# Three elementwise jobs of a chunked scan move from ScalarE to GpSimd and VectorE

## The chip, the cores and the metric

One Trainium2 chip, one core. The time is the device time of one launch in microseconds; the kernel before takes 3613.74 us (median of 3 runs, 3609.18 to 3615.75). A core has TensorE (PE, its weight loads are listed as PEld), VectorE (DVE), ScalarE (ACT), GpSimd (POOL) and SyncE (SP, which here only issues DMAs). Each engine works through its own queue in order; semaphores tie the queues together.

## The reference, cut to what matters

An encoder layer over 3072 tokens (2048 sample, 1024 prompt) of width 1024: an input projection, two mixers, an output projection with layer norm, and a mixture of 16 experts. The change lies in one mixer, a bidirectional state-space scan over chunks of 128 tokens with 8 heads of 64 channels:

```
a_cum = cumsum(dt * a)                       # inside a chunk, per head
decay = exp(where(lower, a_cum[i] - a_cum[j], -inf))
y_diag = einsum((C_i . B_j) * decay, x * dt)
y_off  = einsum(C_i, h_in) * exp(a_cum)
y = (y_fwd + y_bwd + x * d_skip) * silu(z)
y = y * rsqrt(mean(y * y) + eps) * norm_w
```

## The kernel before, in words

`scan_forward` (L683) treats the 24 chunks of 128 tokens one after the other; the backward states stand ready in `h_back` from the stage before it. It is a block with one program for each engine, chunks 0 and 1 written out, chunks 2 to 23 in a loop of two chunks a turn. The programs differ in which chunk a job belongs to, so that one chunk's end lies beside the next one's start. In the turn of chunk m each queue holds, in this order:

- SP (`load`, L726 to L736): the rows and channels of m after `self_mm`, then z of m after `summed`.
- POOL (`prepare`, L750): `sums_b` (the 128x1024 mask `ge` times the dt*a of the backward heads) after `seg_mm` of m-1; `xw` and `skip` (128x512 each) when the rows are there; then `find_root` of m-2 (L768, L770), two instructions on one column that turn the sum of squares into 1/sqrt.
- PE: `start` (the matmuls of `seg` from `sums_f` and `sums_b`, L792 and L793, then the states, then `cb`), `within` of m-1 (L826, L829) after `summed` of m-2, `enter` of m (L817).
- ACT: `exps` of m (two 128x512 exponentials from the banks, L852), then the masks of m+1, each as 8 instructions of 128x128, one for each head, with the head's column as scale: `sums_f` (L883), `weight_f` (L865), `weight_b` (L868); then `squares` of m-1 (L859), which sums y*y, and `scale` of m-2 (L874), which multiplies y by the root; then the store of y by a DMA on ACT's own queue (L877).
- DVE: `begin` of m, seven instructions: `held` (L918), `weight` = `weight_f` + `weight_b` (L923), `h_fore` (L927), `decay` (L930), `off` (L933), `mix` (L938), `off_b` (L943); then y of m-1 (L950), `off` += `off_b` (L954), and y of m-1 times z (`gate`, L959).

Sources matter in what follows. L918, L923, L930, L954 and L959 read both inputs from SBUF; L927, L933, L938, L943 and L950 read one of the two from a PSUM bank ("bank" in the rows).

Of the kernel before, what the change touches and what calls it, by code (L numbers as in the profile page):

```python
# [682 lines left out]
def scan_forward(nc, C, S, xb, bc, zs, d_skip, y_ssd):  # L683
# [3 lines left out]
    with ExitStack() as ctx:  # L687
# [11 lines left out]
        d_here, cleared, masked, masked_f, expd, skipped, xw_ready, rooted, squared = (  # L699
            S(n) for n in ("d_here", "cleared", "masked", "masked_f", "expd", "skipped", "xw_ready", "rooted", "squared"))  # L700
# [23 lines left out]
        with nc.Block() as block:  # L724
            @block.sync
            def _(sp):  # L726
# [10 lines left out]

                load(0, 0, later=False)
# [3 lines left out]
                def chunk(m, j):  # L742
                    load(m, j)
                chunks(sp, chunk)
                for j in range(2):
                    sp.wait_ge(stored[j], 16 * NT // 2)

            @block.gpsimd
            def _(pool):
                def prepare(m, j):  # L750
                    pool.wait_ge(seg_mm, m)
                    pool.nop(nofuse=True)
                    pool.tensor_tensor(sums_b[:], tri(C.ge), wide(C.adt[:, one(m), bwd], P), ALU.mult).then_inc(masked, 1)
                    pool.wait_ge(rows_here[j], m // 2 * 16 + 16)
                    pool.nop(nofuse=True)
                    if later(m):
# [5 lines left out]
                                       d[:].unsqueeze(2).to_broadcast([P, HEADS, HD]), ALU.mult).then_inc(skipped, 1)  # L762

# [20 lines left out]
            def _(pe):  # L784
                def start(m, j):

                    pe.wait_ge(expd, m * 2)
                    pe.wait_ge(masked, m + 1)
                    pe.wait_ge(masked_f, m + 1)
# [57 lines left out]
            def _(act):  # L847
# [13 lines left out]
                def weights(m):  # L861
# [5 lines left out]
                    for h in range(HEADS):  # L867
                        put = act.activation(weight_b[:, h, :], C.ge[:], ACT.Copy, scale=flat(C.dt[:, one(m), HEADS + h:HEADS + h + 1]))  # L868
                    put.then_inc(weight_b_made, 1)

                def scale(m, j):
                    act.wait_ge(rooted, (m + 1) * 2)
                    act.nop(nofuse=True)
                    act.activation(y[:, j, :], y[:, j, :], ACT.Copy, scale=root[:, j:j + 1]).then_inc(normed, 1)  # L874
                    act.wait_ge(normed, m + 1)
                    act.nop(nofuse=True)
                    act.dma_start(y_ssd[piece(m), :], y[:, j, :]).then_inc(stored[j], 16)  # L877

                def sums_fore(m):
                    act.wait_ge(seg_mm, m)  # L880
                    act.nop(nofuse=True)
                    for h in range(HEADS):
                        put = act.activation(sums_f[:, h, :], C.le[:], ACT.Copy, scale=flat(C.adt[:, one(m), h:h + 1]))  # L883
                    put.then_inc(masked_f, 1)

                sums_fore(0)
                weights(0)
                exps(0)
                sums_fore(1)
                weights(1)  # L890
                exps(1)
                sums_fore(2)
                weights(2)
                squares(0, 0)

                def chunk(m, j):
                    exps(m)
                    sums_fore(m + 1)
                    weights(m + 1)
                    squares(m - 1, 1 - j)  # L900
                    scale(m - 2, j)
# [4 lines left out]
                scale(NT - 3, 1)  # L906
                squares(NT - 1, 1)
                scale(NT - 2, 0)
                scale(NT - 1, 1)

            @block.vector
            def _(dve):
                def begin(m, j):
                    at = one(m)
                    slot = dve.snap(slot_of_chunk(m)) if not isinstance(m, int) else m
                    dve.wait_ge(carried, m * 2)
# [43 lines left out]

                dve.memset(h_fore[:, 0, :], 0.0).then_inc(cleared, 1)
                dve.memset(h_fore[:, NT_SAMPLE + 1, :], 0.0).then_inc(cleared, 1)
                dve.wait_ge(cleared, 2)
                begin(0, 0)
                add_off(0, 0)
                begin(1, 1)
# [9 lines left out]
                chunks(dve, chunk)  # L976
                add_self(NT - 1, 1)
                gate(NT - 1, 1)
    S.clear()


def s5_tables(C, S, room, lam_re, lam_im, log_step, b_re, b_im, d_skip):
# [1487 lines left out]
```

## Time and profile before

| | |
|---|---|
| median of 3 runs | 3613.74 us |
| the profiled execution, its own time | 3613.74 us |
| its span, first to last instruction | 3612.0 us |
| granted TensorE clock over the span | 0.935 |
| PE / DVE / ACT / POOL busy | 3104.2 / 1347.3 / 729.5 / 673.7 us |
| the forward scan | about 870 to 1139 us of the span |

The changed stage is some 270 us of 3612; the shares of busy time over the whole span say nothing of it, so its rows are read by window. In rows of instructions the columns are start (us), duration (us), engine, line, operation, output<-inputs, sizes, count, and in brackets the idle time of the engine before it with what ended it. "x8" means that eight like instructions are merged into the row; their records overlap by some 0.08 us each, so a row's first start to the next row's start is what they really take.

### The profile page before, as it was taken

How to read it: one execution, taken by the hardware profiler on the slowest of the kernel's cores; microseconds unless marked ns; L12 is line 12 of the kernel's file. 1: busy time of each engine (PE TensorE's matmuls, PEld its weight loads, DVE VectorE, ACT ScalarE, POOL GpSimd, SP SyncE). 2: the span in 40 equal slices, each digit the busy share in tenths (PEclk: the TensorE clock that was granted, in tenths of full speed). 3: DMA queues.
4: the chain of work that ended last, by engine and by line, in shares of the span. 5: the costliest groups of instructions: out<-in, count | busy, mean ns of one | idle time of the engine just before them, and what ended most of it. 6: DMA issues, size and time to landing. Idle time of an engine off the chain costs nothing. (4 is left out here: it accounts for less than half of the span.)

```text
span 3612.0 us, 42119 instructions
## 1 busy us (share of the span) xinstructions
PE 3104.2 (86%) x13052; PEld 1418.9 (39%) x13052; DVE 1347.3 (37%) x2412; ACT 729.5 (20%) x1588; POOL 673.7 (19%) x698
## 2 busy tenths in 40 slices
PE   8999999955995870986999983999999999999990
PEld 3444444423663620553444442333333333333330
DVE  3224322534885887741343435111111111111116
ACT  1011111112894210111212210111111111111116
POOL 1000000013552101321222220111111111111213
PEclk9999999976997995998999995999999999999995
DMA  6111020122334140346222214344445445254247
GB/s 238 47 56 64 32 76 32 44 102 89 115 111 134 57 196 11 92 132 227 105 94 100 98 53 186 82 139 116 118 116 182 115 119 182 51 184 110 50 109 285
DMA packets 127868, 401.74 MB, mean 111 GB/s; under 512 B 13525, under 2 KB 45013, under 8 KB 119013
## 3 DMA queue, kind: packets, MB, share of 16 engines
q1 hardware_dynamic: 89496, 302.77, 23.5%
q0 software_dynamic: 17024, 58.73, 8.1%
q10 hardware_dynamic: 21266, 39.16, 2.9%
q8 instruction: 49, 0.80, 0.1%
q14 instruction: 33, 0.27, 0.0%
HBM read 882.97 MB, written 115.34 MB: 276 GB/s over the span
## 5 line engine op out<-in xcount | busy, mean ns | idle before, releaser
L2235 PE MATMUL bank<-wg,exp_ht 128*64 128x512 f32 x1792 | 409.0, 599 | 1.1 <-DVE exp_ht L2324 1.1
L2235 PE MATMUL bank<-wu,exp_ht 128*64 128x512 f32 x1792 | 406.2, 595 | 1.0 <-issue 1.0
L2255 PE MATMUL bank<-wd,exp_hid_t 128*64 128x512 f32 x1792 | 394.1, 592 | 0.8 <-issue 0.8
L1686 PE MATMUL bank<-mix_wo,mix_yt 128*128 128x512 f32 x768 | 346.2, 600 | 17.0 <-DMA mix_wr<-in_w_router 9.5
L2190 POOL DMA_INDIRECT v<-exp_out,exp_sink x112 | 158.2, 1413 | 1003.3 <-DVE exp_out L2343 721.9
L472 PE MATMUL bank<-w_in,pro_ht 128*128 128x512 f32 x768 | 337.4, 592 | 0.0
L472 PE MATMUL bank<-pro_ht,w_in 128*128 128x512 f32 x768 | 336.4, 593 | 0.9 <-ACT pro_ht L534 0.9
L2335 DVE SCALAR_TENSOR_TENSOR exp_scale<-exp_g,row_gate,exp_scale 128x1024 f32<-128x1024 f32 x56 | 71.9, 1284 | 488.3 <-ACT exp_scale L2298 488.3
L2255 PEld LDWEIGHTS bank<-wd,exp_hid_t 128*64 128x64 f32 x1792 | 129.1, 137 | 255.8 <-issue 255.8
L2235 PEld LDWEIGHTS bank<-wg,exp_ht 128*64 128x64 f32 x1792 | 124.7, 137 | 233.8 <-issue 227.1
L2235 PEld LDWEIGHTS bank<-wu,exp_ht 128*64 128x64 f32 x1792 | 124.0, 137 | 232.0 <-issue 225.4
L472 PEld LDWEIGHTS bank<-pro_ht,w_in 128*128 128x128 f32 x768 | 143.5, 190 | 174.9 <-issue 173.9
L1686 PEld LDWEIGHTS bank<-mix_wo,mix_yt 128*128 128x128 f32 x768 | 141.1, 191 | 178.8 <-issue 167.1
L472 PEld LDWEIGHTS bank<-w_in,pro_ht 128*128 128x128 f32 x768 | 142.3, 190 | 161.2 <-issue 161.2
L647 POOL TENSOR_TENSOR bac_xw<-bac_rows,dt_to_end 128x512 f32<-128x512 f32 x24 | 29.3, 1221 | 786.5 <-DMA bac_rows<-xb 786.4
L2283 ACT ACTIVATE exp_ht<-bank 128x512 f32<-128x512 f32 x56 | 33.4, 597 | 575.1 <-PE bank L2215 575.1
L347 DVE SCALAR_TENSOR_TENSOR pro_acc<-pro_raw,pro_cw,pro_acc 128x512 f32<-128x512 f32 x192 | 141.8, 751 | 5.7
L2342 DVE TENSOR_TENSOR exp_out<-bank,exp_scale 128x512 f32<-128x512 f32 x56 | 38.7, 691 | 224.5 <-PE bank L2255 224.5
L2292 ACT ACTIVATE exp_hid_t<-bank 128x512 f32<-128x512 f32 x56 | 33.4, 597 | 428.4 <-PE bank L2242 428.4
L316 DVE TENSOR_SCALAR pro_ht<-bank,pro_scale,pro_shift 128x512 f32<-128x512 f32 x40 | 32.4, 809 | 234.0 <-PE bank L422 234.0
L1448 PE MATMUL bank<-out_e,out_bs 64*16 64x256 f32 x256 | 33.3, 404 | 97.5 <-DVE out_e L1410 94.4
L2324 DVE COPY exp_ht<-bank 128x512 f32<-128x512 f32 x56 | 38.7, 691 | 190.3 <-PE bank L2219 190.3
(348 smaller groups left out, 3923.8 us busy)
## 6 DMA issues: line engine op xcount, KB each, us to landing
wg<-in_w_gate SPq DMA_DIRECT2D x112, 2048.0 KB
wu<-in_w_up SPq DMA_DIRECT2D x112, 2048.0 KB
wd<-in_w_down SPq DMA_DIRECT2D x112, 2048.0 KB
ada_wt<-in_w_ada SPq DMA_DIRECT2D x8, 2048.0 KB, 10.7
pro_xt<-in_x SPq DMA_DIRECT2D x6, 2048.0 KB, 9.8
mix_xt<-in_x SPq DMA_DIRECT2D x6, 2048.0 KB, 12.7
v<-mix_kept_v ACTq DMA_DIRECT2D x24, 512.0 KB, 2.6
h<-mix_h ACTq DMA_DIRECT2D x24, 512.0 KB, 3.5
```

The source lines that it names most:

```text
L347: tap = dve.scalar_tensor_tensor(out=acc[:, n % 2, :], in0=x_k, scalar=cw[:, c, k:k + 1], in1=acc[:, n % 2, :], op0=ALU.mult, op1=ALU.add)
L472: mul = pe.matmul(ring[o % RING][:, :], left, right, start=k == 0, stop=k == KT - 1)
L1448: mul = pe.matmul(kernel_bank[g][0:CH5, d * TC:(d + 1) * TC], bs[half(g), j, r, d, :], e[half(g), j, r, d, d * CH5:d * CH5 + TC], start=r ...
L1686: mul = pe.matmul(C.bank[2 + 2 * (a % 2) + q][:, :], yt[:, j, k, a * P:(a + 1) * P], wo[:, k, q * WIDE:(q + 1) * WIDE], start=k == 0, stop ...
L2190: pool.indirect_dma_start(out=v_dram, out_offset=bass.IndirectOffsetOnAxis(ap=sink[:, j, s:s + 1], axis=0), in_=out[rows, j, :], in_offset ...
L2235: mul = pe.matmul(bank[rows, :], ht[:, j, k, rows], of[:, s, k * DE:(k + 1) * DE], start=k == 0, stop=k == KT - 1)
L2255: mul = pe.matmul(bank[rows, :], hid_t[:, j, k, rows], wd[:, s, k * D + q * WIDE:k * D + (q + 1) * WIDE], start=k == 0, stop=k == KD - 1)
L2283: act.activation(ht[:, j, 0:4, :].rearrange("p k n -> p (k n)"), x0[:, :], ACT.Copy).then_inc(taken0, 1)
L2292: act.activation(hid_t[:, j].rearrange("p k n -> p (k n)"), hid_b[:, :], ACT.Copy).then_inc(hid_taken, 1)
L2324: dve.tensor_copy(ht[:, j, 4:KT, :].rearrange("p k n -> p (k n)"), x1[:, :]).then_inc(taken1, 1)
L2335: dve.scalar_tensor_tensor(out=scale[:], in0=g2[:, 1, :], scalar=C.row_gate[:, 1, one(b)], in1=scale[:], op0=ALU.mult, op1=ALU.add).then_i ...
L2342: dve.tensor_tensor(out[:, j, 0:WIDE], out0[:, :], scale[:, 0:WIDE], ALU.mult).then_inc(out0_read, 1)
```

## The change

Per chunk, three jobs change their engine, and one its queue:

- `sums_f` and `weight_b` leave ACT (8 instructions each) and become one 128x1024 instruction each on POOL, inside `prepare`: `sums_f` ahead of `sums_b`, `weight_b` behind `skip`. `weight_f` stays on ACT.
- `scale` of m-2 leaves ACT and becomes a tensor_scalar on DVE, the first instruction of `begin` of m.
- The store of y leaves ACT's queue for SP's, behind the loads of the same turn.
- PE waits for one semaphore of `sums_f` and `sums_b` in place of two.

```diff
--- before.py
+++ after.py
@@ -696,8 +696,8 @@
         square, total, root = sb("square", [P, SSD]), sb("total", [P, 2]), sb("root", [P, 2])
         d = sb("d", [P, HEADS])
         cb, seg, self_y, fore_y, back_y, states = (C.bank[0], C.bank[1:3], C.bank[3], C.bank[4], C.bank[5], C.bank[6:8])
-        d_here, cleared, masked, masked_f, expd, skipped, xw_ready, rooted, squared = (
-            S(n) for n in ("d_here", "cleared", "masked", "masked_f", "expd", "skipped", "xw_ready", "rooted", "squared"))
+        d_here, cleared, masked, expd, skipped, xw_ready, rooted, squared = (
+            S(n) for n in ("d_here", "cleared", "masked", "expd", "skipped", "xw_ready", "rooted", "squared"))
         cb_mm, seg_mm, self_mm, off_mm, states_mm = (S(n) for n in ("cb_mm", "seg_mm", "self_mm", "off_mm", "states_mm"))
         weight_f_made, weight_b_made = S("weight_f_made"), S("weight_b_made")
 
@@ -735,13 +735,21 @@
                         sp.nop(nofuse=True)
                     sp.dma_start(z[:, j, :], zs[piece(m), :]).then_inc(z_here[j], 16)
 
+                def store(m, j):
+                    sp.wait_ge(normed, m + 1)
+                    sp.nop(nofuse=True)
+                    sp.dma_start(y_ssd[piece(m), :], y[:, j, :]).then_inc(stored[j], 16)
+
                 load(0, 0, later=False)
                 load(1, 1, later=False)
                 sp.dma_start(d[:], d_skip.to_broadcast([P, HEADS])).then_inc(d_here, 16)
 
                 def chunk(m, j):
                     load(m, j)
+                    store(m - 2, j)
                 chunks(sp, chunk)
+                store(NT - 2, 0)
+                store(NT - 1, 1)
                 for j in range(2):
                     sp.wait_ge(stored[j], 16 * NT // 2)
 
@@ -750,6 +758,7 @@
                 def prepare(m, j):
                     pool.wait_ge(seg_mm, m)
                     pool.nop(nofuse=True)
+                    pool.tensor_tensor(sums_f[:], tri(C.le), wide(C.adt[:, one(m), fwd], P), ALU.mult).then_inc(masked, 1)
                     pool.tensor_tensor(sums_b[:], tri(C.ge), wide(C.adt[:, one(m), bwd], P), ALU.mult).then_inc(masked, 1)
                     pool.wait_ge(rows_here[j], m // 2 * 16 + 16)
                     pool.nop(nofuse=True)
@@ -761,6 +770,10 @@
                     pool.tensor_tensor(by_head(skip[:, j, :]), by_head(rows[:, j, 0:SSD]),
                                        d[:].unsqueeze(2).to_broadcast([P, HEADS, HD]), ALU.mult).then_inc(skipped, 1)
 
+                    pool.wait_ge(weighted, m)
+                    pool.nop(nofuse=True)
+                    pool.tensor_tensor(weight_b[:], tri(C.ge), wide(C.dt[:, one(m), bwd], P), ALU.mult).then_inc(weight_b_made, 1)
+
                 def find_root(m, j):
 
                     pool.wait_ge(squared, m + 1)
@@ -785,8 +798,7 @@
                 def start(m, j):
 
                     pe.wait_ge(expd, m * 2)
-                    pe.wait_ge(masked, m + 1)
-                    pe.wait_ge(masked_f, m + 1)
+                    pe.wait_ge(masked, m * 2 + 2)
                     for q in range(2):
                         heads = slice(q * 4, q * 4 + 4)
                         pe.matmul(seg[q][:, :], C.gt[:], sums_f[:, heads, :], start=True, stop=False)
@@ -858,61 +870,38 @@
                         act.wait_ge(rooted, m * 2 - 2)
                     act.activation(square[:], y[:, j, :], ACT.Square, accum_out=total[:, j:j + 1]).then_inc(squared, 1)
 
-                def weights(m):
+                def weight_fore(m):
                     act.wait_ge(weighted, m)
                     act.nop(nofuse=True)
                     for h in range(HEADS):
                         put = act.activation(weight_f[:, h, :], C.le[:], ACT.Copy, scale=flat(C.dt[:, one(m), h:h + 1]))
                     put.then_inc(weight_f_made, 1)
-                    for h in range(HEADS):
-                        put = act.activation(weight_b[:, h, :], C.ge[:], ACT.Copy, scale=flat(C.dt[:, one(m), HEADS + h:HEADS + h + 1]))
-                    put.then_inc(weight_b_made, 1)
-
-                def scale(m, j):
-                    act.wait_ge(rooted, (m + 1) * 2)
-                    act.nop(nofuse=True)
-                    act.activation(y[:, j, :], y[:, j, :], ACT.Copy, scale=root[:, j:j + 1]).then_inc(normed, 1)
-                    act.wait_ge(normed, m + 1)
-                    act.nop(nofuse=True)
-                    act.dma_start(y_ssd[piece(m), :], y[:, j, :]).then_inc(stored[j], 16)
-
-                def sums_fore(m):
-                    act.wait_ge(seg_mm, m)
-                    act.nop(nofuse=True)
-                    for h in range(HEADS):
-                        put = act.activation(sums_f[:, h, :], C.le[:], ACT.Copy, scale=flat(C.adt[:, one(m), h:h + 1]))
-                    put.then_inc(masked_f, 1)
-
-                sums_fore(0)
-                weights(0)
+
+                weight_fore(0)
                 exps(0)
-                sums_fore(1)
-                weights(1)
+                weight_fore(1)
                 exps(1)
-                sums_fore(2)
-                weights(2)
+                weight_fore(2)
                 squares(0, 0)
 
                 def chunk(m, j):
                     exps(m)
-                    sums_fore(m + 1)
-                    weights(m + 1)
+                    weight_fore(m + 1)
                     squares(m - 1, 1 - j)
-                    scale(m - 2, j)
                 chunks(act, chunk, last=NT - 2)
                 chunk(NT - 2, 0)
                 exps(NT - 1)
                 squares(NT - 2, 0)
-                scale(NT - 3, 1)
                 squares(NT - 1, 1)
-                scale(NT - 2, 0)
-                scale(NT - 1, 1)
 
             @block.vector
             def _(dve):
-                def begin(m, j):
+                def begin(m, j, scale_last=True):
                     at = one(m)
                     slot = dve.snap(slot_of_chunk(m)) if not isinstance(m, int) else m
+                    if scale_last:
+                        scale(m - 2, j)
+
                     dve.wait_ge(carried, m * 2)
                     dve.nop(nofuse=True)
                     dve.tensor_tensor(by_head(held[:]), by_head(flat(h_fore[:, one(slot), :])), wide(C.whole[:, at, fwd], HD),
@@ -958,12 +947,17 @@
                     dve.wait_ge(summed, m * 2 + 1)
                     dve.tensor_tensor(y[:, j, :], y[:, j, :], z[:, j, :], ALU.mult).then_inc(summed, 1)
 
+                def scale(m, j):
+                    dve.wait_ge(rooted, (m + 1) * 2)
+                    dve.nop(nofuse=True)
+                    dve.tensor_scalar(y[:, j, :], y[:, j, :], root[:, j:j + 1], None, ALU.mult).then_inc(normed, 1)
+
                 dve.memset(h_fore[:, 0, :], 0.0).then_inc(cleared, 1)
                 dve.memset(h_fore[:, NT_SAMPLE + 1, :], 0.0).then_inc(cleared, 1)
                 dve.wait_ge(cleared, 2)
-                begin(0, 0)
+                begin(0, 0, scale_last=False)
                 add_off(0, 0)
-                begin(1, 1)
+                begin(1, 1, scale_last=False)
                 add_self(0, 0)
                 add_off(1, 1)
                 gate(0, 0)
@@ -974,8 +968,10 @@
                     add_off(m, j)
                     gate(m - 1, 1 - j)
                 chunks(dve, chunk)
+                scale(NT - 2, 0)
                 add_self(NT - 1, 1)
                 gate(NT - 1, 1)
+                scale(NT - 1, 1)
     S.clear()
 
 
```

POOL, the turn of one chunk in the loop, before (ISA rows are waits and no-operations, REGISTER_ALU rows compute a count to wait for):

```order
L753 ISA
L753 TENSOR_TENSOR fwd_sums_b<-ge,adt 128x1024
L754 ISA
L757 REGISTER_ALU
L759 ISA
L759 TENSOR_TENSOR fwd_xw<-fwd_rows,dt_to_end 128x512
L761 TENSOR_TENSOR fwd_skip<-fwd_rows,fwd_d 128x512
L768 TENSOR_SCALAR fwd_root<-fwd_total 128x1
L769 ISA
L770 TENSOR_TENSOR fwd_root<-fwd_root,minus_half 128x1
```

The same turn after the change:

```order
L762 ISA
L762 TENSOR_TENSOR fwd_sums_b<-ge,adt 128x1024
L763 ISA
L766 REGISTER_ALU
L768 REGISTER_ALU
L768 TENSOR_TENSOR fwd_xw<-fwd_rows,dt_to_end 128x512
L770 TENSOR_TENSOR fwd_skip<-fwd_rows,fwd_d 128x512
L775 REGISTER_ALU
L775 TENSOR_TENSOR fwd_weight_b<-ge,dt 128x1024
L781 TENSOR_SCALAR fwd_root<-fwd_total 128x1
L782 ISA
L783 TENSOR_TENSOR fwd_root<-fwd_root,minus_half 128x1
```

The two roots now stand behind `weight_b`, and the row ahead of this piece is the new `fwd_sums_f<-le,adt` (L761): the roots of one turn are followed at once by two 128x1024 instructions of the next.

DVE, where one chunk's turn ends and the next begins, before:

```order
L954 TENSOR_TENSOR fwd_off<-fwd_off,fwd_off_b 128x512
L957 REGISTER_ALU
L958 ISA
L959 TENSOR_TENSOR fwd_y<-fwd_y,fwd_z 128x512
L916 REGISTER_ALU
L918 ISA x2
L918 TENSOR_TENSOR fwd_held<-fwd_h_fore,whole 128x512
L921 REGISTER_ALU
L923 TENSOR_TENSOR fwd_weight<-fwd_weight_f,fwd_weight_b 128x1024
```

The same place after the change:

```order
L943 TENSOR_TENSOR fwd_off<-fwd_off,fwd_off_b 128x512
L946 REGISTER_ALU
L947 REGISTER_ALU
L948 TENSOR_TENSOR fwd_y<-fwd_y,fwd_z 128x512
L953 TENSOR_SCALAR fwd_y<-fwd_y,fwd_root 128x512
L905 REGISTER_ALU
L907 ISA x2
L907 TENSOR_TENSOR fwd_held<-fwd_h_fore,whole 128x512
L910 REGISTER_ALU
L912 TENSOR_TENSOR fwd_weight<-fwd_weight_f,fwd_weight_b 128x1024
```

`scale` (L953) stands directly behind `gate` (L948) and ahead of everything of the next chunk. Its root belongs to the chunk whose `gate` is the row above it: `begin` of m scales m-2, and the turn of m-1 ended with `gate` of m-2.

## Rows read from the trace of the kernel before

**Rows 1.** length; PE, PEld, DVE, ACT, POOL busy (instructions); clock; DMA share; GB/s.
```profile
896.00:1125.00 229.00, 209.26 (x947) 142.22 (x946) 198.22 (x223) 204.51 (x636) 112.80 (x109) 1.00 0.36 112
```

**Rows 2.** ACT's groups, 912 to 1110 us: busy us, mean ns, idle before them.
```profile
L868 ACT ACTIVATE fwd_weight_b<-ge,dt 128x128 f32<-128x128 f32 x157 | 47.9, 391 | 0.0
L852 ACT ACTIVATE fwd_decay<-bank 128x512 f32<-128x512 f32 x38 | 20.6, 595 | 17.3 <-issue 9.6 <-ACT fwd_y L874 7.7
L874 ACT ACTIVATE fwd_y<-fwd_y,fwd_root 128x512 f32<-128x512 f32 x19 | 13.5, 710 | 0.0
```

**Rows 3.** DVE's and POOL's groups in the same window, same columns.
```profile
L930 DVE TENSOR_TENSOR fwd_decay<-fwd_decay,fwd_weight 128x1024 f32<-128x1024 f32 x19 | 33.7, 1776 | 23.8 <-ACT fwd_decay L852 23.8
L954 DVE TENSOR_TENSOR fwd_off<-fwd_off,fwd_off_b 128x512 f32<-128x512 f32 x20 | 25.5, 1277 | 0.0
...
L753 POOL TENSOR_TENSOR fwd_sums_b<-ge,adt 128x1024 f32<-128x1024 f32 x19 | 36.0, 1896 | 0.0
L759 POOL TENSOR_TENSOR fwd_xw<-fwd_rows,dt_to_end 128x512 f32<-128x512 f32 x20 | 20.8, 1042 | 52.5 <-DMA fwd_rows<-xb 52.5
```

**Rows 4.** `decay` on DVE over the whole stage: min/median/max ns, first and last start.
```profile
L930 DVE TENSOR_TENSOR fwd_decay<-fwd_decay,fwd_weight x24: 1211/1734/2001, 888.1 to 1123.1; 128x1024 f32<-128x1024 f32 x24
```

**Rows 5.** timeline where POOL and DVE meet, at 886 to 889 us.
```profile
886.60 1.90 POOL L753 TENSOR_TENSOR fwd_sums_b<-ge,adt 128x1024 f32<-128x1024 f32 x1 [3.84 <-PE bank L793]
...
888.05 1.52 DVE L930 TENSOR_TENSOR fwd_decay<-fwd_decay,fwd_weight 128x1024 f32<-128x1024 f32 x1
...
888.45 2.02 POOL L759 TENSOR_TENSOR fwd_xw<-fwd_rows,dt_to_end 128x512 f32<-128x512 f32 x1
```

**Rows 6.** timeline where POOL and DVE meet, at 901 to 905 us.
```profile
901.45 1.04 POOL L759 TENSOR_TENSOR fwd_xw<-fwd_rows,dt_to_end 128x512 f32<-128x512 f32 x1 [5.59 <-DMA fwd_rows<-xb]
901.84 0.68 DVE L950 TENSOR_TENSOR fwd_y<-fwd_off,bank 128x512 f32<-128x512 f32 x1
...
902.43 0.68 DVE L954 TENSOR_TENSOR fwd_off<-fwd_off,fwd_off_b 128x512 f32<-128x512 f32 x1
902.45 1.57 POOL L761 TENSOR_TENSOR fwd_skip<-fwd_rows,fwd_d 128x512 f32<-128x512 f32 x1
903.03 1.53 DVE L959 TENSOR_TENSOR fwd_y<-fwd_y,fwd_z 128x512 f32<-128x512 f32 x1
```

**Rows 7.** timeline of the stage's last chunk, from `gate` to `scale`.
```profile
1135.74 0.69 DVE L959 TENSOR_TENSOR fwd_y<-fwd_y,fwd_z 128x512 f32<-128x512 f32 x1
1136.47 0.63 ACT L859 ACTIVATE fwd_square<-fwd_y 128x512 f32<-128x512 f32 x1 [5.69 <-DVE fwd_y L959]
...
1137.62 0.55 POOL L770 TENSOR_TENSOR fwd_root<-fwd_root,minus_half 128x1 f32<-128x1 f32 x1
...
1138.32 0.72 ACT L874 ACTIVATE fwd_y<-fwd_y,fwd_root 128x512 f32<-128x512 f32 x1 [0.52 <-POOL fwd_root L770]
```

**Rows 8.** a DVE tensor_scalar of 128x512 in SBUF, in another stage: min/median/max ns.
```profile
L344 DVE TENSOR_SCALAR pro_acc<-pro_raw,pro_cw x48: 485/486/489, 162.7 to 734.8; 128x512 f32<-128x512 f32 x48
```

**Rows 9.** PE's timeline around two pauses in a later stage.
```profile
1451.56 3.46 PE L1448 MATMUL bank<-out_e,out_bs 64*16 64x256 f32 x16 [3.12 <-DVE out_lags L1426]
1454.95 2.00 PE L1462 MATMUL bank<-out_e,out_st 64*128 64x256 f32 x16
1459.85 1.97 PE L1472 MATMUL bank<-out_toe,out_ut 128*128 128x256 f32 x8 [2.91 <-DMA out_toe<-kernels]
```

**Rows 10.** clock of the two stretches behind those pauses; columns of rows 1.
```profile
1451.40:1454.80 3.40, 3.24 (x16) 1.22 (x16) 3.33 (x6) 0.00 (x0) 0.00 (x0) 0.51 0.12 19
1458.20:1461.60 3.40, 1.75 (x8) 1.44 (x8) 0.00 (x0) 0.00 (x0) 0.00 (x0) 1.00 0.34 125
```

**Rows 11.** PE's timeline, where one chunk begins.
```profile
992.32 1.10 PE L792 MATMUL bank<-fwd_sums_f,gt 128*128 128x512 f32 x2 [1.03 <-ACT fwd_sums_f L883]
```

## The prediction

> **What bounds the kernel now.** I read the windows first: over nine tenths of the stage, from 896 to 1125 us, PE is busy 209.3 of 229 us, ACT 204.5, DVE 198.2 and POOL 112.8, at clock 1.00 [rows 1]. Three engines are near 0.9 and one is half idle, so the order of waits decides. The chunk's length comes from the starts of `decay` on DVE: 24 of them from 888.1 to 1123.1 us [rows 4], 235.0/23 = 10.2 us a chunk. ACT comes next: its 128x128 mask instructions take 391 ns as recorded and 0.305 us one after the other (47.9 us for 157) [rows 2], so three sets of 8 make 7.3 us, with 1.1 for the exponentials, 0.8 for the square and 0.7 for `scale` 9.9 us a chunk. What idle ACT has, 17.3 us in 19 chunks, lies ahead of the exponentials and behind its own `scale` and store, not behind another engine [rows 2]. DVE waits 23.8 us in 19 chunks for those exponentials [rows 3], and PE begins its chunk 1.03 us late, for `sums_f` [rows 11]. So ACT's queue sets the chunk, PE is 1.0 us behind it, and POOL has room: that is the view in which the change looks good.
>
> The last view is the timeline where POOL and DVE meet. `decay` alone takes 1.21 us and on average 1.78 [rows 3, 4]; `off` += `off_b` takes 1.28 on average against 0.68 at its shortest [rows 3, 6]. At 888.05 `decay` is queued while POOL's `sums_b` runs to 888.50, and ends at 889.57, which is 888.36 + 1.21; POOL's `xw`, queued at 888.45, then takes 2.02 us in place of 1.04 and ends about 0.9 us behind `decay`'s end [rows 5]. At 902.43 `off` += `off_b` starts first, `skip` on POOL waits for it (1.57 for 1.04 us), and `gate`, queued on DVE at 903.03, takes 1.53 for 0.68 us, until `skip` is done [rows 6]. So each fully blocks the other, the hand-over saves 0.13 us, and where both have work queued they take turns. An instruction of DVE with one input from a bank is free of it: L950 took 0.68 us inside `xw` [rows 6].
>
> **The change, part by part.** ACT loses two sets of 8 (2 x 2.44 us) and `scale` (0.71): about 5.5 us a chunk, and no longer bounds.
>
> POOL gets two 128x1024 instructions like `sums_b`, 1.90 us each [rows 3]: its wide work goes from 1.90 + 2 x 1.04 = 4.0 to 7.8 us a chunk. As time on POOL's queue that would fit. As time in which DVE is shut out of its five instructions with two SBUF inputs it does not fit beside 2 x 1.13 + 3 x 0.60 = 4.1 us of DVE's own.
>
> DVE gets `scale`. Its price is bounded by a tensor_scalar of the same size, 0.486 us, of which 0.08 overlaps the next [rows 8]: 0.4 us. Its place costs more. It stands behind `gate` of the same chunk, and its root has to come from ACT's square and POOL's two root instructions: in the last chunk `gate` ends at 1136.43 and ACT's `scale` could start at 1138.32 [rows 7], 1.9 us. Before, ACT did `scale` of m-2 some 10 us later, beside other work; now DVE stands still for it in every chunk, with all of `begin` (`held` to `off_b`, and so `mix` for PE) queued behind.
>
> DVE's own turn without blocking: three instructions of 128x1024 at 1.13 and seven of 128x512 at 0.60 us (starts in [rows 6] are 0.60 apart) make 7.6, with 0.1 for short waits between dependent ones 7.7; `scale` 0.4; round trip 1.9. That is 10.0 us, already no better than the 10.2 of now.
>
> Then the turns of the two engines. The root is POOL's last instruction of its turn, and `sums_f` and `sums_b` of the next chunk follow it at once, since their wait (`seg` of the chunk before) is over long ago. The root's signal reaches another engine 0.15 us after its end [rows 7], so POOL is first: `scale` waits out `sums_f`, 1.90 - 0.13 - 0.15 = 1.6 us. While it runs, `sums_b` is queued and comes next; `held` waits it out, 1.90 less 0.13 and 0.08: 1.7 us. Later `xw` and `skip` wait for `decay` and for the rows, POOL's cost and not DVE's, and `weight_b` falls on `off` += `off_b`, which today meets `skip` for 0.6 us: I put 0.8. Sum 10.0 + 1.6 + 1.7 + 0.8 = 14.1 us a chunk.
>
> The other queues have room in 14.1 us. PE needs 209.3/229 x 10.2 = 9.3 us; its `enter` ends about 4 us before DVE reads the bank. SP's store waits for `scale`, with the next rows queued behind it; these also wait for `within` of the last chunk, which ends some 1.3 us ahead of `scale`'s end, so they move by about 1.5 us and `xw` with them, inside PE's and DVE's slack. PE will pause about 2.5 us a chunk for `gate`. In a later stage a pause of 3.12 us is followed by a stretch at 0.51, where 16 matmuls of 64x256 took 3.46 against 2.00 us, one of 2.91 by a stretch at 1.00 [rows 9, 10]; a chunk that loses the clock so loses 1.5 us of PE time, within its slack.
>
> The sum: (14.1 - 10.2) x 22 chunks = 86, and 1.9 us at the start, where `sums_f` on POOL now stands ahead of the first `seg`. The profiled execution took 3613.7 us (span 3612.0), which is the median of the runs; 3613.7 + 88 = 3702.
>
> The one term no row here shows is whether `scale` takes part in the blocking: no tensor_scalar meets POOL. It has one SBUF input, as the free L950 has; but it takes 0.486 us for the 512 columns for which a two-input instruction takes 0.68, so it seems to read more than one input's worth at a time. If it is free, `held` waits for the rest of `sums_f` (1.2 us) and `weight` for `sums_b` (1.6), and the chunk is 13.3 us: 3613.7 + 3.1 x 22 + 2 = 3684. I take the first, since of what is shut out the most is the same in both. The Trainium skill ("SBUF — State Buffer", Who interferes with whom) speaks against the change as a whole: a tensor_scalar can enter a mode that uses the pair of ports VectorE shares with GpSimd, and whoever issues first holds it for the whole instruction. By that rule it is 3702 and not 3684; on instructions with two inputs the trace agrees ([rows 5, 6], 2.02 and 1.53 us), on tensor_scalar nothing here shows it.
>
> **The rivals.**
> - The two engines fall into a better order. If they never wait while the other's work could run, the shared resource alone needs 3 x 1.86 + 2 x 1.00 of POOL and 4.1 + 0.4 of DVE: 12.1 us, so (12.1 - 10.2) x 22 + 2 = 44, 3658 us. For it: today's order came to rest with only 1.1 us blocked a chunk. Against: root, then `sums_f`, then `sums_b` is fixed by POOL's queue, and the round trip comes on top.
> - ACT's relief wins, the other side. If blocking hides in DVE's waits (1.2 us a chunk for the exponentials [rows 3], which go) and the round trip overlaps, PE sets the chunk at 9.3 us: 3613.7 - 0.9 x 23 = 3593. With the round trip and no blocking it is 10.0 us: 3609. Faster or equal holds only if what DVE is shut out of and the round trip together stay under 10.2 - 8.1 = 2.1 us; the round trip alone is 1.9. For it: before, the same blocking cost nothing, as ACT was later. Against: DVE was then 90% busy and is now first.
> - PE at half clock. If pauses keep it at 1.2 GHz, PE needs 18.6 us a chunk: (18.6 - 10.2) x 22 = 185, 3799 us. Against: at half clock it would have no pauses left, and the pause laid out is below 2.91.
>
> **How the numbers follow.** The forecast (3684 to 3702, a few us either way) 0.72, the better order 0.14, PE's clock, in part or whole, 0.06, ACT's relief 0.08, of which half within 0.2% (7 us, about what this kernel's measurement tells from no change). So slower 0.92, same 0.04, faster 0.04. The predicted time is 3700, two under the sum for the unshown term. The range of 8 in 10 runs from the better order, 3660, to 3722, which is the sum with 0.9 us more blocked in each chunk (`decay` behind `xw`).
>
> **What would show it.** `decay` starts about 14 us apart. DVE's idle time ahead of `scale` is about 2 us with POOL's root as what ended it. `scale` is recorded at 2.0 us or more (0.49 if it is free), `held` at 2.3 in place of 0.68. POOL's busy share rises to two thirds, ACT's falls below 0.4. The stages behind are as long as before. Wrong is the forecast if `held` stays at 0.68 us, if idle before `scale` is near nothing, or if the matmuls of the stage run at a clock below 0.9.

## The result and the profile after

The changed kernel takes 3702.05 us (median of 4 runs, 3698.97 to 3707.16) against 3612.09 us: 1.025 times, 95% interval 1.0232 to 1.0268, slower by 90 us. The forecast was 3700, the sum 3702.

The page of the changed kernel, its span and its busy times:

```profile
span 3693.6 us, 41508 instructions
PE 3150.9 (85%) x13052; PEld 1447.5 (39%) x13052; DVE 1425.2 (39%) x2436; ACT 604.6 (16%) x1180; POOL 760.7 (21%) x746
```

ACT is busy 125 us less and POOL 87 us more than before; that is the moved work. VectorE is 78 us busier, and `scale` is only 24 x 0.49 = 12 us of that. The stage's window (columns of [rows 1]) and the starts of `decay` ([rows 4] of before):

```profile
896.00:1210.00 314.00, 249.01 (x935) 167.00 (x934) 271.38 (x251) 91.08 (x264) 194.92 (x153) 0.88 0.26 83
```

```profile
L919 DVE TENSOR_TENSOR fwd_decay<-fwd_decay,fwd_weight x24: 1210/1212/2316, 885.3 to 1205.1; 128x1024 f32<-128x1024 f32 x24
```

`decay` starts (1205.1 - 885.3)/23 = 13.90 us apart where it was 10.22. The difference, 3.68 x 23 = 85 us, is the whole of it. The spans of the two profiled executions differ by 82, since the scan starts 4.3 us earlier in the second one (SP's first load at 866.12 and not at 870.40), although nothing ahead of it was changed. The stages behind the scan take 2473 us in both. ACT is busy 0.29 of the window (0.89 before), POOL 0.62 (0.49), PE 0.79 (0.91). One chunk's end and the next one's start, from the timeline:

```profile
1002.49 0.68 DVE L948 TENSOR_TENSOR fwd_y<-fwd_y,fwd_z 128x512 f32<-128x512 f32 x1
1003.29 0.63 ACT L871 ACTIVATE fwd_square<-fwd_y 128x512 f32<-128x512 f32 x1 [4.14 <-DVE fwd_y L948]
...
1004.45 0.55 POOL L783 TENSOR_TENSOR fwd_root<-fwd_root,minus_half 128x1 f32<-128x1 f32 x1
1004.96 1.90 POOL L761 TENSOR_TENSOR fwd_sums_f<-le,adt 128x1024 f32<-128x1024 f32 x1
1005.10 2.04 DVE L953 TENSOR_SCALAR fwd_y<-fwd_y,fwd_root 128x512 f32<-128x512 f32 x1 [1.94 <-POOL fwd_root L783]
...
1006.82 2.08 POOL L762 TENSOR_TENSOR fwd_sums_b<-ge,adt 128x1024 f32<-128x1024 f32 x1
1007.06 2.38 DVE L907 TENSOR_TENSOR fwd_held<-fwd_h_fore,whole 128x512 f32 x1
1007.37 0.35 SPq L741 DMA_DIRECT2D y_ssd<-fwd_y  x1
1008.32 0.34 SPq L731 DMA_DIRECT2D fwd_rows<-xb  x1
...
1009.37 1.21 DVE L912 TENSOR_TENSOR fwd_weight<-fwd_weight_f,fwd_weight_b 128x1024 f32<-128x1024 f32 x1
```

Read it from the top. `gate` ends at 1003.17. Square and root follow on ACT and POOL, and VectorE does nothing for 1.94 us (the bracket behind `scale`). At 1004.96, 0.14 us before the root's signal reaches VectorE, POOL has begun `sums_f`. `scale`, 0.49 us by [rows 8], is recorded at 2.04; it ends at 1007.14, 0.28 us behind `sums_f`. `sums_b` was queued by then and goes next; `held` takes 2.38 us for 0.68. `weight` begins at 1009.37, 6.2 us after `gate`'s end. The rows marked SPq are DMAs issued by SyncE. They show a second thread: the store at 1007.37 waits for `scale`, and the next rows are asked for only at 1008.32.

The groups of VectorE, and `xw` of POOL, over 912 to 1200 us, where [rows 3] stood for before (busy us, mean ns | idle before):

```profile
L907 DVE TENSOR_TENSOR fwd_held<-fwd_h_fore,whole 128x512 f32 x20 | 47.6, 2378 | 0.0
L953 DVE TENSOR_SCALAR fwd_y<-fwd_y,fwd_root 128x512 f32<-128x512 f32 x20 | 40.8, 2038 | 38.7 <-POOL fwd_root L783 38.7
L943 DVE TENSOR_TENSOR fwd_off<-fwd_off,fwd_off_b 128x512 f32<-128x512 f32 x21 | 30.7, 1461 | 0.0
L912 DVE TENSOR_TENSOR fwd_weight<-fwd_weight_f,fwd_weight_b 128x1024 f32<-128x1024 f32 x21 | 25.4, 1212 | 0.0
...
L768 POOL TENSOR_TENSOR fwd_xw<-fwd_rows,dt_to_end 128x512 f32<-128x512 f32 x21 | 31.0, 1474 | 60.3 <-DMA fwd_rows<-xb 60.3
```

`scale` is shut out 2.04 - 0.49 = 1.55 us a chunk, `held` 2.38 - 0.68 = 1.70, `off` += `off_b` 1.46 - 0.68 = 0.78. `weight` and `decay` take their bare 1.21 us. It is POOL that waits for `decay` now (`xw` 1.47 for 1.04). VectorE's own turn as the prediction has it (7.7 us, and 0.4 for `scale`), the wait of 1.94 and the 4.03 shut out make 14.07 us; two starts of `scale` are 14.04 apart.

### The profile page after: what moved, and what is told of

The parts are those of the page before. It is cut to its first block and busy times, and to the rows that moved or that the text cites. A ratio compares the mean times of both kernels' runs of the same rounds, so it can differ in the third digit from the quotient of the medians.

```text
span 3693.6 us, 41508 instructions
## 1 busy us (share of the span) xinstructions
PE 3150.9 (85%) x13052; PEld 1447.5 (39%) x13052; DVE 1425.2 (39%) x2436; ACT 604.6 (16%) x1180; POOL 760.7 (21%) x746
```

## The experiments

Two theories were set against each other from the start. A: VectorE's instructions with two SBUF inputs, and `scale`, cannot run while POOL reads SBUF (below, what they exclude each other from is called the port), so the added POOL work is paid on VectorE, on top of the round trip of `scale`, from `gate` through ACT's square and POOL's root back to VectorE. B: only the round trip and the order of the queues cost. A third, C, came in with the expectations: POOL's own queue is too full. Times are medians; the kernel before stood at 3616.2 to 3616.4 us beside these runs, so compare by the ratio. "Chunk" is the distance of `decay`'s starts, over 23 intervals. The edits are shown shortened to the lines that matter, and the remarks in them were added for the reader.

| kernel | time, us | ratio to before (95%) | chunk, us |
|---|---|---|---|
| before | 3612 to 3616 | 1 | 10.22 |
| changed | 3702.1 | 1.0250 (1.0232 to 1.0268) | 13.90 |
| `scale` back on ACT | 3666.8 | 1.0148 (1.0133 to 1.0164) | 12.30 |
| `scale` alone moved | 3651.6 | 1.0095 (1.0079 to 1.0110) | 11.72 |
| masks that only write | 3676.9 | 1.0172 (1.0157 to 1.0188) | 12.97 |
| the same, `scale` with two inputs | 3637.5 | 1.0064 (1.0048 to 1.0079) | 11.33 |
| changed, stores a turn later | 3691.0 | 1.0209 (1.0193 to 1.0224) | 13.65 |
| changed, `scale` late, stores later | 3670.6 | 1.0155 (1.0139 to 1.0170) | 12.38 |
| `scale` alone, late, stores later | 3608.6 | 0.9984 (0.9975 to 0.9993) | 9.86 |
| store alone moved, a turn later | 3605.8 | 0.9973 (0.9962 to 0.9983) | 9.84 |
| store alone moved, same turn | 3819.2 | 1.0566 (1.0547 to 1.0585) | 18.92 |

### Each half of the change alone

`scale` and its store back on ACT, the masks left on POOL:

```diff
-                    if scale_last:
-                        scale(m - 2, j)          # VectorE, and store(m - 2, j) on SyncE
+                    scale(m - 2, j)              # ScalarE, behind squares, with its store
```

> The changed kernel with scale and its store back on ScalarE, sums_f and weight_b still on GpSimd: the round trip gate, square, root, scale is off VectorE, the added GpSimd work stays. Theory A (GpSimd and VectorE shut each other out, in turns): VectorE's two-input instructions still wait out the 128x1024 instructions, so the chunk is about 12 us in place of 14.0 and the time about 3655 us (3640 to 3665), with held or weight recorded well above their 0.68 and 1.21 us. Theory B (only the round trip through three engines and the order of the queues costs; the long records are waits of another kind): the chunk goes back to 10 us or less, 3605 to 3614. Theory C (GpSimd's own queue is too full): it holds 9.0 us of work a chunk, under 10.2, so also no more than 3614.

Measured 3666.8 us, 1.8 us above A's range and 53 above B's and C's. Groups of VectorE and POOL, 912 to 1110 us:

```profile
L949 DVE TENSOR_TENSOR fwd_y<-fwd_y,fwd_z 128x512 f32<-128x512 f32 x16 | 36.4, 2272 | 0.0
L920 DVE TENSOR_TENSOR fwd_decay<-fwd_decay,fwd_weight 128x1024 f32<-128x1024 f32 x15 | 27.6, 1840 | 17.2 <-ACT fwd_decay L856 17.2
L944 DVE TENSOR_TENSOR fwd_off<-fwd_off,fwd_off_b 128x512 f32<-128x512 f32 x16 | 23.1, 1447 | 0.0
...
L754 POOL TENSOR_TENSOR fwd_sums_b<-ge,adt 128x1024 f32<-128x1024 f32 x16 | 45.0, 2815 | 0.0
L767 POOL TENSOR_TENSOR fwd_weight_b<-ge,dt 128x1024 f32<-128x1024 f32 x16 | 37.0, 2313 | 0.0
```

With no round trip on VectorE at all the shut-outs stay, but not on `held` and `weight`, where I had expected them (0.68 and 1.21 us, their bare times). `gate` (2.27 for 0.68) meets `weight_b`, `off` += `off_b` meets `skip`, `decay` meets `sums_f`, and POOL loses 1.3 us a chunk itself (`sums_b` 2.82 for 1.90, `weight_b` 2.31 for 1.89). The shut-outs add up to about 3.0 us on VectorE, where `decay` and `off` += `off_b` of the kernel before made 1.2 [rows 3]; the added 1.8 us make up most of the 2.08 by which the chunk grew. I had counted on less, since I had not seen that `gate` takes its turn behind `weight_b`.

The other half, `scale` on VectorE and its store on SP with the masks on ACT:

```diff
-                    scale(m - 2, j)              # ScalarE
+                    if scale_last:
+                        scale(m - 2, j)          # VectorE, ahead of held; store(m - 2, j) on SyncE
```

> The kernel before with scale on VectorE and the store on SyncE's queue alone; the masks stay on ScalarE. Theory A: the round trip of 1.9 us stands on VectorE, and scale and held meet sums_b, which follows the root at once; about 11.5 us a chunk, 3640 us (3630 to 3650). Theory B: the round trip of 1.9 us is all of the loss, so the whole slowdown of 90 us should stay or nearly so, above 3680, if the masks' place costs nothing; if B means only 10.1 us a chunk it is 3612. The two parts add up in A (42 + 30 is less than 88): each lets the other's waits fall on VectorE's path.

Measured 3651.6 us, 1.6 us above A's range: the group of `scale` over 912 to 1110 us says why it is not only a round trip.

```profile
L963 DVE TENSOR_SCALAR fwd_y<-fwd_y,fwd_root 128x512 f32<-128x512 f32 x17 | 34.7, 2040 | 32.9 <-POOL fwd_root L778 32.9
```

Each `scale` waits 1.94 us for the root (32.9/17) and is then shut out 1.55 us by `sums_b`, which in this order follows the root. `held`, which I had expected to meet `sums_b` too, takes its bare 0.68. The slowdowns of the halves add up to 1.0243, the whole is 1.0250. So the two halves simply add; my expectation had 42 + 30 us of 88 and the rest in their meeting. Neither half pays for itself.

### Is it the reading of SBUF?

POOL's two new instructions as memsets of 128x2048 (1.80 us each, against 1.90), which read nothing. The forward sums and the backward weights are then zero: this kernel leaves out that part of the computation, and so does the next one:

```diff
-pool.tensor_tensor(sums_f[:], tri(C.le), wide(C.adt[:, one(m), fwd], P), ALU.mult).then_inc(masked, 1)
+pool.memset(two_f[:], 0.0).then_inc(masked, 1)
...
-pool.tensor_tensor(weight_b[:], tri(C.ge), wide(C.dt[:, one(m), bwd], P), ALU.mult).then_inc(weight_b_made, 1)
+pool.memset(two_b[:], 0.0).then_inc(weight_b_made, 1)
```

> The changed kernel with GpSimd's two new instructions as memsets of 128x2048 into wider tiles: about as long as the 128x1024 products (1.7 to 1.9 us each by the memsets of before, 0.85 ns a column), and they read nothing from SBUF. The forward sums and the backward weights are zero, so that part of the computation is left out; waits, order and sizes of all else are as in the changed kernel. Theory A with the block on reads only: held and off+=off_b fall back to 0.68 us where they met sums_f and weight_b, about 11.5 to 12.5 us a chunk with sums_b still there, 3640 to 3665. If tensor_scalar also needs a write side that GpSimd holds, scale stays at about 2.0 us behind the memset; if it was shut out by reads alone, it falls to 0.49. Theory C (GpSimd's time in its queue): nothing changes, 3700. Theory B: nothing changes, 3700.

Measured 3676.9 us, above what A gave and below the 3700 of B and C. The timeline:

```profile
1001.90 1.80 POOL L764 MEMSET fwd_two_f<- 128x2048 f32 x1
1002.05 1.93 DVE L956 TENSOR_SCALAR fwd_y<-fwd_y,fwd_root 128x512 f32<-128x512 f32 x1 [1.94 <-POOL fwd_root L786]
1003.67 2.06 POOL L765 TENSOR_TENSOR fwd_sums_b<-ge,adt 128x1024 f32<-128x1024 f32 x1
1003.90 2.37 DVE L910 TENSOR_TENSOR fwd_held<-fwd_h_fore,whole 128x512 f32 x1
...
1010.99 1.80 POOL L778 MEMSET fwd_two_b<- 128x2048 f32 x1
...
1011.99 0.68 DVE L946 TENSOR_TENSOR fwd_off<-fwd_off,fwd_off_b 128x512 f32<-128x512 f32 x1
```

Two readings. `off` += `off_b` at 1011.99 ran its bare 0.68 us inside the memset of 1010.99 to 1012.79: two SBUF inputs do not meet an instruction that only writes. `scale`, a tensor_scalar with one input, does meet it (1.93 us for 0.49, ending 0.28 us behind the memset's end at 1003.70). And `held` still waits for `sums_b`, which reads; my expectation had it meet `sums_f`, which was never so in this order; its 1.7 us a chunk, 39 us, cover the miss of 12. The chunk is 0.93 us shorter than in the changed kernel, nearly all of it the 0.78 of `off` += `off_b` and the 0.11 by which `scale` is shorter.

If that is right, `scale` in a form with two inputs, slower when alone, must be free of the memset:

```diff
-dve.tensor_scalar(y[:, j, :], y[:, j, :], root[:, j:j + 1], None, ALU.mult).then_inc(normed, 1)
+dve.tensor_tensor(y[:, j, :], y[:, j, :], root[:, j:j + 1].to_broadcast([P, SSD]), ALU.mult).then_inc(normed, 1)
```

> The kernel with memsets in place of sums_f and weight_b (that part left out, as before), and scale written as a tensor_tensor of y and the root spread over 512 columns, so that it has two inputs in SBUF and takes 0.68 us in place of 0.49. If the memset shut out the tensor_scalar because that form also needs GpSimd's write side, this form is free of it: scale 0.68 us in place of 1.93, held 0.68 in place of 2.37, since neither meets a reading GpSimd instruction, and only sums_b then waits for VectorE; the chunk falls from 13.0 to 10.2 to 10.9 us, 3612 to 3630 us. If the block is by any GpSimd instruction, scale stays near 2.0 and the time at 3677 or a little above.

```profile
1000.00 1.81 POOL L764 MEMSET fwd_two_f<- 128x2048 f32 x1
1000.16 0.69 DVE L956 TENSOR_TENSOR fwd_y<-fwd_y,fwd_root 128x512 f32<-128x512 f32 x1 [1.93 <-POOL fwd_root L786]
...
1000.77 0.68 DVE L910 TENSOR_TENSOR fwd_held<-fwd_h_fore,whole 128x512 f32 x1
...
1001.37 1.22 DVE L915 TENSOR_TENSOR fwd_weight<-fwd_weight_f,fwd_two_b 128x1024 f32<-128x1024 f32 x1
...
1001.77 2.57 POOL L765 TENSOR_TENSOR fwd_sums_b<-ge,adt 128x1024 f32<-128x1024 f32 x1
...
1003.10 2.32 DVE L922 TENSOR_TENSOR fwd_decay<-fwd_decay,fwd_weight 128x1024 f32<-128x1024 f32 x1
```

`scale` (0.69 us) and `held` (0.68) run inside the memset, `weight` (1.22) starts before its end, and the time falls by 39 us to 3637.5 with an instruction that by itself is 0.2 us longer. The form of the instruction, not its length, decided. The time in POOL's queue did not either: POOL is busy 756 us in the one kernel and 760 in the other, so C cannot explain these 39 us. The time is above the expected 3612 to 3630 because the turn passes on: `sums_b` waits for `weight` (2.57 for 1.90) and then shuts out `decay` (2.32 for 1.21), which I had left out.

### Is it the place of `scale`?

In the changed kernel, `scale` behind `decay` in place of the head of the turn, and each store a turn later on SP:

```diff
-                    if scale_last:
-                        scale(m - 2, j)
-
                     dve.wait_ge(carried, m * 2)
...
+                    if scale_last:
+                        scale(m - 2, j)
                     dve.wait_ge(off_mm, m + 1)
```

> The changed kernel with scale moved inside VectorE's turn, from ahead of held to behind decay, and the stores a turn later on SyncE's queue so that no load waits for them. Theory A (shut-outs plus a round trip that nothing covers): the round trip of 1.9 us now runs beside held, weight, h_fore and decay, so VectorE has no wait for the root, while its two-input instructions still wait out sums_f, sums_b and weight_b: 12.1 to 12.5 us a chunk against 13.9, about 3660 us (3650 to 3670). If the round trip were all of the loss, it would be back at 3610.

Measured 3670.6 us. From its timeline:

```profile
1000.90 2.90 POOL L765 TENSOR_TENSOR fwd_sums_f<-le,adt 128x1024 f32<-128x1024 f32 x1
1001.97 2.12 DVE L956 TENSOR_SCALAR fwd_y<-fwd_y,fwd_root 128x512 f32<-128x512 f32 x1
...
1009.23 2.38 DVE L951 TENSOR_TENSOR fwd_y<-fwd_y,fwd_z 128x512 f32<-128x512 f32 x1
```

`scale` has no idle time ahead of it (recorded at 2.12, shut out by `sums_f`) and `gate` takes 2.38 us behind `weight_b`, as in the kernel with `scale` back on ACT. So the wait for the root is gone. What is left, 2.2 us a chunk above before, is the port: VectorE is shut out 1.63 us at `scale`, 1.70 at `gate` and 0.77 at `off` += `off_b`, which with its own 8.1 and 0.3 idle makes 12.5 us against the 12.38 measured. The kernel that differs in `scale`'s place alone is the one with only the stores a turn later (3691.0, below): by the ratios the place is worth 20 us.

The same move with the masks on ACT, where of the wide mask jobs POOL has only `sums_b`:

```diff
-                    scale(m - 2, j)              # ScalarE
+                    scale(m - 2, j)              # VectorE, between decay and off
...
+                    store(m - 3, 1 - j)          # SyncE
```

> Only scale on VectorE, behind decay, with the masks on ScalarE and the stores on SyncE's queue a turn later: it differs from the store-only kernel (3606 us) in who does scale. Theory A: VectorE's turn holds 7.7 us of its own, 0.4 for scale and some 1.5 us shut out, about 9.9 us a chunk, so the same time as the store-only kernel within 4 us, 3603 to 3611, and so about 45 us less than scale at the head of the turn (3652). If shut-outs grow with one more instruction that takes part in them, 10.3 us and 3616.

Measured 3608.6 us. The multiplication on VectorE costs next to nothing against the store-only kernel below (3605.8); the head of the turn made it dear. It is still shut out, 2.11 us on average, but `decay`, which in the store-only kernel waits out `sums_b` (2.91), now takes its bare 1.21. Against `scale` alone at the head of the turn (1.0095) this is 0.9984, with the store's place also changed.

### The store in SP's queue

Stores a turn later, nothing else changed in the changed kernel:

```diff
                 def chunk(m, j):
                     load(m, j)
-                    store(m - 2, j)
+                    store(m - 3, 1 - j)
```

> The changed kernel with one thing changed: stores a turn later on SyncE's queue, so that the loads of the next rows no longer stand behind a store that waits for scale. The rows then land about 1.5 us earlier and xw and skip on GpSimd with them. If the late rows cost something by themselves (xw falls on decay and weight_b on off+=off_b), the chunk shortens by 0.2 to 0.6 us and the time is 3688 to 3698; if the loads wait for TensorE anyway, 3702.

Measured 3691.0 us, 0.4% less by the ratios (15 us, of which the two intervals leave some 6 to 24). The store no longer waits for the `scale` that is still to come, and `xw` begins 2.8 us behind `held`'s start where it was 4.75 (1007.06, and 1011.81 for `xw`):

```profile
1006.99 0.36 SPq L741 DMA_DIRECT2D y_ssd<-fwd_y  x1
...
1009.37 0.33 SPq L731 DMA_DIRECT2D fwd_rows<-xb  x1
...
1010.08 2.38 DVE L911 TENSOR_TENSOR fwd_held<-fwd_h_fore,whole 128x512 f32 x1
...
1012.88 1.61 POOL L772 TENSOR_TENSOR fwd_xw<-fwd_rows,dt_to_end 128x512 f32<-128x512 f32 x1 [0.98 <-DMA fwd_rows<-xb]
```

Then the store alone, in the kernel before, with `scale` still on ACT, a turn later on SP:

```diff
-                    act.wait_ge(normed, m + 1)
-                    act.nop(nofuse=True)
-                    act.dma_start(y_ssd[piece(m), :], y[:, j, :]).then_inc(stored[j], 16)
...
                     load(m, j)
+                    store(m - 3, 1 - j)
```

> The kernel before with one thing changed: the store of y goes through SyncE's queue, one turn later than in the changed kernel (behind the loads of m stands the store of m-3), so that no load waits for a scale that is still to come. ScalarE bounds the kernel before, and 1.06 us of its chunk lie between the end of scale and the exponentials, with the wait for scale's own end and the DMA issue in it. Theory A and all others: ScalarE's chunk shortens by 0.5 to 0.9 us, until TensorE at 9.3 us follows, 9.6 to 9.9 us a chunk: 3600 us (3596 to 3606), faster by 0.3%. If the DMA issue was hidden, 3612.

Measured 3605.8 us: faster than both kernels, 0.9973 (0.9962 to 0.9983). Window of the stage, ACT's timeline around `scale`, and `decay`'s group over 912 to 1110 us:

```profile
896.00:1112.00 216.00, 208.83 (x919) 139.59 (x918) 211.56 (x220) 200.66 (x626) 114.46 (x109) 1.00 0.39 119
...
1001.08 0.71 ACT L886 ACTIVATE fwd_y<-fwd_y,fwd_root 128x512 f32<-128x512 f32 x1
...
1001.69 1.06 ACT L864 ACTIVATE fwd_decay<-bank 128x512 f32<-128x512 f32 x2
...
L939 DVE TENSOR_TENSOR fwd_decay<-fwd_decay,fwd_weight 128x1024 f32<-128x1024 f32 x20 | 58.1, 2905 | 2.5
```

ACT's exponentials follow `scale`'s start by 0.61 us, where 1.8 us lay between in the kernel before, with the DMA's issue and the wait for `scale`'s own end in them; the edit takes out both. PE and VectorE are busy 0.97 and 0.98 of the window. And VectorE's share holds 1.7 us a chunk of `decay` waiting out `sums_b`: now that ACT is early, this is where the port begins to cost.

The same edit with the store where the change puts it:

```diff
                     load(m, j)
-                    store(m - 3, 1 - j)
+                    store(m - 2, j)
```

> The kernel before with the store of y on SyncE's queue in the place that the changed kernel gives it (behind the loads of m stands the store of m-2), while scale stays on ScalarE. It differs from the store-only kernel in that place alone. ScalarE scales m-2 at the end of its turn of m, and the next rows on SyncE's queue now wait for it: the rows of m+1 are asked for only after gate of m-1, and by the layout of the kernel before xw, the states and h_fore follow them one behind the other, some 17 us a chunk, 3770 us (3740 to 3790). If the loads run ahead of need and the order of the queue does not matter, 3606 as in the store-only kernel. Whichever comes out says whether the store's place was harmless in the changed kernel only because scale had been put at the head of VectorE's turn.

Measured 3819.2 us, 203 us slower than before and 213 slower than its twin. Waits between 912 and 1300 us:

```profile
SPq L740 <- ACT fwd_y L882: 341.1, 20, 18.3
POOL fwd_xw L767 <- DMA fwd_rows<-xb: 283.9, 19, 15.9
PE bank L807 <- POOL fwd_xw L767: 155.2, 19, 8.8
```

SP stands 341 us behind ACT's `scale` of m-2 with the next rows queued behind it; `xw` waits for the rows, PE for `xw`. In the changed kernel, where `scale` comes at the head of VectorE's turn, the same order of lines costs 15 us and not 200. I had expected 3770. The chunk is 18.9 us and not 17; the clock is 0.77 over 896 to 1320 us (0.909 over the whole span), and matmuls at the lower of its two levels stand in this chain (the four `xw` matmuls take 2.07 us, 1.03 in the changed kernel), so that is the likely remainder. It was not tested by itself.

## Why the prediction was right, and where it was not

- ACT bounded the kernel before, POOL had room in its queue: held. ACT is busy 125/24 = 5.2 us a chunk less (5.5 forecast), and nothing came of it. Taking 1.2 us from ACT by the store alone gained 10 us.
- Round trip, 1.9 us: held, 1.94.
- Taking turns: held down to the order of the instructions. Forecast 1.6, 1.7 and 0.8 us for `scale`, `held` and `off` += `off_b`; measured 1.55, 1.70 and 0.78.
- The unshown term, whether `scale` takes part: it does, by 2.04 us here and by 1.93 against an instruction that only writes. The rule of the Trainium skill ("SBUF — State Buffer", Who interferes with whom), that a tensor_scalar can take the pair of ports for a whole instruction, holds in this trace. Its other half, that two SBUF inputs meet only a GpSimd instruction that reads, holds too: 0.68 us inside a memset, 2.32 against `sums_b`.
- The chunk was put at 14.1 us over 22 chunks and 1.9 us at the start, 88 us. It measured 14.04 between two starts of `scale` (1005.10, 1019.14) and 13.90 over 23 intervals; the stage grew by 85. From SP's first load to the first `decay` it took 1.5 us more (19.2 against 17.7). That forecast and median agree within 2 us is partly luck: the runs of the changed kernel spread over 8 us, and the stages ahead of the scan, which were not changed, differ by 4.3 us between the two profiled executions.
- The other branch of the unshown term was added up wrongly. By its own terms, 10.0 + 1.2 + 1.6 + 0.8, a free `scale` gives 13.6 us and about 3690, not 13.3 and 3684. No run decides that number, as `scale` was not free.
- "SP's store ... they move by about 1.5 us and `xw` with them, inside PE's and DVE's slack": this step failed. `xw` moved by 2.0 us (4.75 against 2.80 behind `held`'s start), and not inside slack. Stores a turn later give back 15 us by the ratios, 6 by `decay`'s starts (0.25 x 23); how much of the rest is scatter stays open. The delay moved `xw`, `skip` and `weight_b`, so `weight_b` fell on `off` += `off_b` (1.46 us on average). Without it, in two chunks of three, `off` += `off_b` takes its bare 0.68 us, `decay` 1.46 for 1.21, and the chunk 13.52. So part of the 0.8 us that I had put down for `weight_b` was the price of the store's place. And I called the store's place a matter of 1.5 us without seeing that only `scale`'s place kept it from 200.
- PE's clock: I wrote that a chunk could lose it within slack, and also that a stage clock below 0.9 would speak against the forecast. It was 0.88, with pauses of up to 2.50 us between 912 and 1201 us, below the 2.91 after which it had held before. The timeline of two chunks, and the two starts of `scale` around a chunk at a mean clock of 0.71, show how little the loss cost:

```profile
1004.24 1.89 PE L841 MATMUL bank<-fwd_rows,fwd_mix 128*128 128x64 f32 x16
1005.10 2.04 DVE L953 TENSOR_SCALAR fwd_y<-fwd_y,fwd_root 128x512 f32<-128x512 f32 x1 [1.94 <-POOL fwd_root L783]
...
1017.36 1.15 PE L838 MATMUL bank<-fwd_skip,ident 128*128 128x512 f32 x2 [2.44 <-DVE fwd_y L948]
...
1018.30 3.52 PE L841 MATMUL bank<-fwd_rows,fwd_mix 128*128 128x64 f32 x16
...
1019.14 2.04 DVE L953 TENSOR_SCALAR fwd_y<-fwd_y,fwd_root 128x512 f32<-128x512 f32 x1 [1.93 <-POOL fwd_root L783]
...
1061.28 2.04 DVE L953 TENSOR_SCALAR fwd_y<-fwd_y,fwd_root 128x512 f32<-128x512 f32 x1 [1.94 <-POOL fwd_root L783]
1075.55 2.04 DVE L953 TENSOR_SCALAR fwd_y<-fwd_y,fwd_root 128x512 f32<-128x512 f32 x1 [1.93 <-POOL fwd_root L783]
...
1061.26:1075.30 14.04, 13.99 (x49) 10.19 (x48) 12.28 (x11) 4.01 (x12) 8.30 (x7) 0.71 0.26 81
```

The 16 matmuls of `within` took 1.89 us in one chunk and 3.52 in the next, and `scale` starts 14.04 us apart all the same. So it does in eighteen of the twenty chunks from 906.78 to 1188.25 (14.04 or 14.05). The other two took 14.27 and 14.37: there PE ran at 0.71 and 0.70 and was busy for practically the whole chunk, though another chunk at 0.70, from 934.86 on, took 14.05. The clock so cost 0.6 us of the 85 at most. The sign was a bad one; the statement that PE has some 4 us of slack was the good one.
- The rival of a better order (12.1 us, 3658): not reached by this kernel. Moving `scale` late came to 12.38.

## What to carry to other kernels

Before moving elementwise work to GpSimd, add up not its queue but the time in which VectorE would have instructions with two SBUF inputs to run, or a tensor_scalar like `scale` here (one SBUF input, 0.49 us for 512 columns where the two-input form takes 0.69; shut out even by a memset), and look in the trace for VectorE instructions recorded long beside GpSimd's. Do not put an instruction that needs a result of the turn just finished at the head of the next turn, if it can stand further back. A store is better out of a full engine's queue, but behind the loads of its turn it must be one whose data are already there.

## What the runs showed that was not expected

- The place of one store in SP's queue, one turn earlier or later, is 213 us of 3600.
- A 0.69 us instruction was worth 39 us over a 0.49 us one, because the shorter form is shut out by a GpSimd memset and the longer is not.
- PE ran part of the chunks at the lower level (0.88 over the stage) with no pause above 2.50 us between 912 and 1201, where it had held after a single one of 2.91 us [rows 9, 10]. PE pauses up to three times a chunk here, for `sums_b` (1.03 us), `xw` (0.70) and `gate` (1.3 to 2.5). The longest does not decide alone: behind 2.44 us at 1017.36 the 16 matmuls took 3.52 us, behind 2.49 at 1087.81 they took 1.89. What decides is not shown.
